# Another rule for the order of work in a decoder layer: banks counted in the estimate, strands ahead of the FFN

### Which function is being tuned?

```python
def layer_forward(x, conv_buf, lru_h, pool_buf, mem_k, mem_v, pos0, p):
    x = x + 0.5 * swiglu(rmsnorm(x, p['ffn1_norm']), ...)          # D_FF = 2816
    h = rmsnorm(x, p['mix_norm'])
    u_lru, gate, u_pool = jnp.split(h @ p['w_in'], [512, 1024], axis=-1)
    u_conv, conv_buf = causal_conv(u_lru, conv_buf, p['conv_w'], p['conv_b'])
    hs, lru_h = rglru(u_conv, lru_h, ...)                          # scan over time
    y_lru = jax.nn.gelu(gate) * hs
    y_pool, pool_buf = pool_mixer(u_pool, pool_buf, pos0, p['pool_w'], p['pool_scale'])
    x = x + jnp.concatenate([y_lru, y_pool], axis=-1) @ p['w_out']
    x = x + cross_attend(rmsnorm(x, p['xattn_norm']), mem_k, mem_v, p['xattn_wq'], p['xattn_wo'])
    x = x + 0.5 * swiglu(rmsnorm(x, p['ffn2_norm']), ...)
    return x, conv_buf, lru_h, pool_buf
```

### Which lines change?

`Pace.take` now notes when the bank that it hands out comes free, and the next group of matmuls is counted from then at the earliest. The counter goes: lanes with equal times are stepped in their fixed order, in which the FFN stands last. A strand's time is now at least the estimated time of VectorE less 3.5 us; the FFN's is not.

```diff
@@ class Pace
     def __init__(self):
-        self.P = self.A = self.D = self.Q = self.L = 0.0
+        self.P = self.A = self.D = self.Q = self.L = self.room = 0.0
@@
     def take(self):
         b = min(self.bank, key=lambda b: (self.bank[b], b))
-        self.bank.pop(b)
+        self.room = max(self.room, self.bank.pop(b))
@@
     def pe(self, cols, after=0.0):
-        self.P = max(self.P, after) + cols / 2390.0
+        self.P = max(self.P, after, self.room) + cols / 2390.0
+        self.room = 0.0
         return self.P + 0.25
@@ def walk
     opening()
-    live = [[0.0, i, g] for i, g in enumerate((early(), blocks_a(), mixer_s(), blocks_a1(), stats_b(), blocks_b0(), blocks_b1(), sample(), main()))]
+    ffns = main()
+    live = [[0.0, i, g] for i, g in enumerate((early(), blocks_a(), mixer_s(), blocks_a1(), stats_b(), blocks_b0(), blocks_b1(), sample(), ffns))]
     while live:
-        for lane in sorted(live, key=lambda lane: (max(lane[0], K.P), lane[1])):
-            lane[1] += 9
+        for lane in sorted(live, key=lambda lane: (max(lane[0], K.P, K.D - 3.5 if lane[2] is not ffns else 0.0), lane[1])):
             due = next(lane[2], None)
             if due is None:
                 live.remove(lane)
```

### What does the profiler show before the change?

How to read it: one execution, slowest core, us unless ns; L and a number is a source line. 1 busy time by engine, 2 the same in 40 slices (tenths; PEclk the granted TensorE clock), 3 DMA queues, 4 the chain that set the end, 5 groups by cost and what they waited for, 6 DMA issues and landing times.

```text
span 1460.9 us, 23504 instructions; the slowest of 8 cores (1452.9 to 1460.9 us)
## 1 busy us (share of the span) xinstructions
PE 1394.0 (95%) x7756; PEld 689.7 (47%) x7756; DVE 850.1 (58%) x1580; ACT 484.9 (33%) x902; POOL 143.9 (10%) x303
## 2 busy tenths in 40 slices
PE   4999999999999998999999999999999999999995
PEld 1555555444444553445444444444444445555552
DVE  3654544587746565646466775657756664444445
ACT  2321411155433347134224543317144241010122
POOL 1001000001100111111111010011110000000000
PEclk9999999999999999999999999999999999999998
DMA  9789544357664999699978655366644475334302
GB/s 228 120 192 179 98 72 66 59 81 104 102 97 67 159 174 166 107 168 174 154 128 144 102 103 94 66 114 98 113 83 73 69 153 121 61 63 73 66 16 116
DMA packets 44326, 161.59 MB, mean 111 GB/s; under 512 B 5296, under 2 KB 7344, under 8 KB 42672
## 3 DMA queue, kind: packets, MB, share of 16 engines
q0 software_dynamic: 38448, 137.77, 58.4%
q1 hardware_dynamic: 5760, 22.30, 4.7%
HBM read 286.14 MB, written 11.67 MB: 204 GB/s over the span
## 4 chain that ended last, share of the span: by engine, by line
PE 82%; DVE 7%; ACT 3%; issue 3%; DMA 3%; DVEq 0%; SPq 0%; ACTq 0%; POOL 0%; POOLq 0%
PE psb L360 76%; PE psb L488 4%; DVE hF L865 2%; DVE hM L865 2%; DMA ring<-wq 1%; PE psb L564 1%; DMA ring<-f1d 1%; DMA xT<-x 1%; DVE xT L844 1%; PE psb L528 1%; DVE xT L865 1%; PE psb L542 1%; DVE R L963 1%; ACT RS L777 0%; ACT rstd L619 0%
## 5 line engine op out<-in xcount | busy, mean ns | idle before, releaser
L360 PE MATMUL psb<-hF,ring 128*128 128x512 bf16 (+1 forms) x3520 | 670.7, 349 | 10.8 <-DVE xT L844 5.4
L360 PEld LDWEIGHTS psb<-hF,ring 128*128 128x128 bf16 x3520 | 314.4, 98 | 347.7 <-issue 27.2
L360 PE MATMUL psb<-a,ring 128*128 128x512 bf16 (+1 forms) x1760 | 340.4, 353 | 13.6 <-DVE xT L844 5.6
L603 ACT ACTIVATE sgt<-psb 128x512 f32<-128x512 f32 (+1 forms) x220 | 116.9, 534 | 429.0 <-PE psb L360 391.2
L828 DVE SCALAR_TENSOR_TENSOR sgt<-sgt,psb 128x512 f32<-128x512 f32 (+1 forms) x220 | 133.3, 606 | 201.9 <-ACT sgt L603 200.7
L360 PEld LDWEIGHTS psb<-a,ring 128*128 128x128 bf16 x1760 | 158.5, 99 | 183.2 <-issue 28.0
L844 DVE SCALAR_TENSOR_TENSOR xT<-psb,xT 128x512 f32<-128x512 f32 (+1 forms) x240 | 138.4, 607 | 93.0 <-PE psb L360 90.7
L836 DVE TENSOR_TENSOR a<-sgt,psb 128x512 bf16<-128x512 f32 (+1 forms) x220 | 133.7, 608 | 63.2 <-PE psb L360 42.4
L360 PE MATMUL psb<-hM,ring 128*128 128x512 bf16 x640 | 148.4, 379 | 1.8 <-DVE hM L865 1.8
L360 PEld LDWEIGHTS psb<-hM,ring 128*128 128x128 bf16 x640 | 61.8, 98 | 75.3 <-issue 4.7
L611 ACT ACTIVATE hM<-xT 128x512 bf16<-128x512 f32 x68 | 42.0, 632 | 146.7 <-DVE xT L1058 59.2
(11 more groups left out here) (161 smaller groups left out, 1032.7 us busy)
## 6 DMA issues: line engine op xcount, KB each, us to landing
ring<-f1gu POOLq DMA_DIRECT2D x44, 512.0 KB, 9.1
ring<-f2gu POOLq DMA_DIRECT2D x44, 512.0 KB, 5.6
ring<-win POOLq DMA_DIRECT2D x30, 512.0 KB, 6.4
ring<-wout POOLq DMA_DIRECT2D x20, 512.0 KB, 6.1
ring<-wq POOLq DMA_DIRECT2D x20, 512.0 KB, 6.5
ring<-wo POOLq DMA_DIRECT2D x20, 512.0 KB, 6.5
ring<-ck POOLq DMA_DIRECT2D x16, 512.0 KB, 10.8
ring<-cv POOLq DMA_DIRECT2D x16, 512.0 KB, 11.8
```

The lines of the kernel that those rows point to most:

```text
L360: ins = self.e.matmul(out, l, r, start=(i == 0), stop=(i == len(pairs) - 1))
L603: e.activation(C.sgt[t_][:, 0:W], C.psb[slot[0]][:, 0:W], AF.Tanh, scale=0.5).then_inc(*self.up("tanh", "t", F, t, fl, b))
```

### What were the times without the change?

| | before |
|---|---|
| median of 3 runs | 1464.26 us (1460.21 to 1586.68) |
| the profiled execution, its own time | 1462.44 us |
| its span on the slowest core | 1460.9 us (cores 1452.9 to 1460.9) |
| TensorE matmul busy | 1394.0 us, 95% |
| VectorE busy | 850.1 us, 58% |
| ScalarE busy | 484.9 us, 33% |
| GpSimd busy | 143.9 us, 10% |
| TensorE's share of the chain that ended last | 82% |
| granted TensorE clock, mean of the cores | 0.986 to 0.992 |
| HBM | 286.14 MB read, 11.67 MB written |

### What was expected?

The prediction took TensorE to bound the kernel, busy for 1393.95 of 1461 us. From 1464 us it took 5 us for bank waits and 3 us for the clock, and added 3 us for slab waits: 1459 us, range 1442 to 1482.

### Did it help?

Run time went down by 1.3%.

| | before | with the change |
|---|---|---|
| runs | 1464.26, 1460.21 us | 1443.63, 1444.07, 1443.37 us |
| ratio, 95% interval | | 0.9873 [0.984, 0.9906], about 18.6 us faster |
| span of the profiled execution, slowest core | 1460.9 us | 1442.1 us |
| spans of the eight cores | 1452.9 to 1460.9 us | 1439.2 to 1442.1 us |
| TensorE matmul busy | 1394.0 us | 1386.0 us |

The account below looks back on a forecast made before the run.

Parts of the forecast that it names:

- Only idle time and the clock can move: Whole kernel: matmuls are only reordered, so 1394 us of TensorE work stay; only 67 us of idle time and the clock move.
- Counting the bank makes TensorE meet fewer banks that aren't free, worth 5 us: Inner waits for residual additions: an estimate nearer TensorE's real time was to take 5 us off their 11.0 us.
- The other short waits stay: Inside the kernel: only residual waits got a gain; single waits, such as 3.0 us for sample attention's ScalarE step, got none.
- The 2.7 us for a weight slab: Inside the kernel: named as a single short wait of TensorE for a weight slab, 2.7 us.
- The 32 us of inner idle time: Between the kernel's first and last norms: about 32 us idle; gaining over 2% needs nearly all of it, chance 0.03.
- Strands first leave FFN work as filler, worth 3 us of the clock: Around 580 us, granted clock 0.83: earlier strands leave more FFN work for later, sparing perhaps 3 us.
- Strands first crowd the slabs, 3 us lost; at worst 1494 us: Where DMA share is 1.04: 3 us of new slab waits; sample-row attention crowding could give 1494 us; over 2% slower: 0.11.

### Why was the prediction right or wrong?

The main cause of the measured outcome is the limit on VectorE's backlog. Put into the old kernel by itself it made it 0.7% faster (ratio 0.993), and taken out of the changed kernel it gave back the whole gain (0.9991). In all four pairs of kernels that differ only in it, it takes 10 to 34 us off, and the waits for a residual addition between 400 and 1200 us fall with it each time (from 11.0, 7.8, 7.6 and 8.9 us to 2.2, 0, 0 and 2.2 us). What it does is seen at a norm at some 450 us: with the strands held back while VectorE is behind, FFN matmuls run across VectorE's 5.38 us of norm products, where TensorE waited 2.7 us without the limit. The whole change measured 1.27% faster, 18.6 us. The limit by itself gives 10 us of that; the other 8 us come only where the fixed order of the lanes and the counted bank stand beside it.

The prediction was 1459 us: a gain of 5 us from shorter waits for banks, 3 us from the clock, and 3 us lost to waits for weight slabs. The side was right and the time lay in its range, but the gain was put down to parts that by themselves made the kernel slower, so the side was in part luck; the size was off by 15 us, for these reasons.

- *Only idle time and the clock can move.* Right in the main. The matmuls are as many as before, 7756, the first 23 us and the last idle stretch did not change, and of 18.8 us between the slowest cores 10.8 us are idle time and 8.0 us busy time. Over the six cores whose traces have their records complete, idle time fell by 12.2 us and busy time by 5.2 us (cores 0 and 6 lack some 145 records of matmuls).
- *Counting the bank makes TensorE meet fewer banks that aren't free, worth 5 us.* This is the step that failed. The waits for a residual addition did shrink, by 8.8 us (from 11.0 to 2.2 us), but the bank isn't what did it: counted alone it left 7.6 us of them and made the kernel 21 us slower, with 24.7 us of waits for hidden tiles, the longest behind strand work on VectorE. The limit alone took the residual waits down to the same 2.2 us, and with the limit and the fixed order but no counted bank none was left. I had read a wait "for a residual addition" as one for a bank that the estimate had miscounted, when it was a bank that VectorE freed late (the four waits of 2.1 to 2.7 us each stood right behind 4 to 11 us of norm products, and at two of them short attention groups had just taken banks); and I gave the limit, the one part that acts on that, no term in the sum.
- *The other short waits stay.* Wrong in sum. (The 2.7 us for a weight slab, read as one wait, were two, the longer 2.1 us.) Waits of 3.0 us and 1.2 us for the sample attention, 1.8 us for a query tile and 1.0 us for a gate-and-up slab are gone as well, while a new one of 6.6 us for a hidden tile came in. Between 400 and 1200 us all waits together fell from 28 to 18 us, as much as the idle time. The 32 us of inner idle time had been taken as mostly fixed, and a third of it went.
- *Strands first leave FFN work as filler, worth 3 us of the clock.* Right in sign for the clock, wrong in its cause. The granted clock of the slowest core rose from 0.986 to 0.992, and its busy time fell by 8.0 us, but these are two different cores. Core 7, which has 0.992 in both traces, fell by 2.2 us, and core 2, which has 0.989 in both, by 5.9 us; so by estimate 2 to 6 of the 8.0 us go with the clock, and over the six cores with complete records it rose only from 0.9895 to 0.9907. That split is by comparison of cores and not by an experiment, and what else shortened the busy time stays open. The fixed order by itself, though, made the kernel 11 us slower and let the clock fall to 0.982 to 0.988; with the limit alone it was 0.989 to 0.992. The low clock comes behind idle time: it is 0.83 in the 20 us with the wait of 6.6 us in the changed kernel, and was 0.83 in the 20 us with waits of 3.0 and 1.2 us before. The Trainium skill, "Trainium Architecture — The Big Picture", section "What this means for kernel authors", says that TensorE runs at 1.2 or 2.4 GHz depending on recent activity; the traces agree: the granted clock is 1.00 in stretches without long waits, and 0.50 in the last 11 us of the kernel before, in which TensorE has no matmul.
- *Strands first crowd the slabs, 3 us lost; at worst 1494 us.* Did not happen. Slab waits went from 6.2 to 6.5 us, and the DMA share fell from 0.92 to 0.74 at 600 to 800 us and rose at 800 to 1200 us, to 0.71 and 0.76 where it had been 0.54 and 0.57: loads were spread over more of the span. The two kernels that did get slower (the fixed order alone, 1473 us, and the bank alone, 1483 us) did so mostly through waits for hidden tiles of VectorE (10.4 and 24.7 us), while their slab waits were 8.7 and 8.1 us.

What stays open: the fixed order and the counted bank made the kernel 11 and 21 us slower when either was alone, no different from before as a pair (0.9991 [0.9981, 1.0002]), and 2 to 7 us faster each where the limit was there, mostly within the noise. Every variant is a new order of the whole program, and a single unlucky neighbour, as the 8.9 us for one sum of squares, weighs as much as such an effect; the runs show the sums, not that these two rules would help in general. The limit counts only VectorE's backlog: the new wait of 6.6 us in the changed kernel stands behind a VectorE that itself waited for ScalarE. Other values than 3.5 us were not tried.

### What carries over to other kernels?

Where one program order serves all engines, the engine that evicts can decide when the busiest one stalls. Try holding new work back while its estimated backlog is more than a few microseconds (3.5 us here, in one kernel), and let only the busiest engine's filler through. A wait names the instruction that ended it, not the cause; look at what its engine did in the 10 us before it, and charge each part of a change to the engine that it acts on. Parts of an ordering rule don't add up, so take each out of the finished kernel before you credit it.

### What did the runs show that was not expected?

A fuller estimate can make a worse order. TensorE does wait for banks (2.68 us at 456 us in the kernel before), and an estimate that counts this cost 21 us by itself (ratio 1.0142). In the order that came of it steps of the strands stood ahead of a hidden tile, for the longest wait of 12.4 us; that the same holds for the rest of the 21 us is not shown.

A 5.4 us run of norm products on VectorE, with 2.4 us of attention work ahead of it, cost TensorE nothing where it had FFN work whose inputs and banks were ready (12.9 us of it in the changed kernel, 12.25 us with the limit alone), and 2.7 us where short attention groups took banks beside it (the kernel before, and the changed one without the limit).
